# A hybrid state-space and short-convolution stage with its small operations in another order

## The edit

It reorders the program of each engine in the hybrid stage, with the order of marks to match. Every operation keeps its operands, except that the normed meta tokens are written in two halves and the input marks u0 and u1 stand behind them. On TensorE the unit z 1 and the sum of squares go ahead of the meta transpose, the reciprocal's transpose ahead of z 2, the cumulative sums one half unit earlier (h = 2), the fourth group of decays at h = 10, and the transposed outputs of chunk 1 and the first decays of chunk 2 at h = 18. On ScalarE and VectorE sums, decays, state copies and additions, and the norm of the outputs move ahead of a weight split, of taps or of a reciprocal.

```diff
--- before.py
+++ after.py
@@ -1552,22 +1552,22 @@
         ZU, XU, SU, WU, EU = 0, 4, 12, 24, 32
         N6 = 3 * LAYERS
         W_ORDER = (4, 5, 6, 7, 0, 1, 2, 3)
-        QM = Marks(sem("hybrid_pe"), ["stat", "meta_t", "sum0", "rs_t", "dt_t", "dt", "tok0", "cum", "s0", "tok1", "l10", "l11", "l12",
+        QM = Marks(sem("hybrid_pe"), ["stat", "sum0", "meta_t", "rs_t", "dt_t", "dt", "tok0", "cum", "s0", "tok1", "l10", "l11", "l12",
                                       "sc_stat0", "l13", "y1", "s1", "sc_stat1", "tok2", "f1", "l20", "l21", "l22", "l23", "sc_stat2",
                                       "y2", "sc_stat3", "f2", "out0", "out1", "out2",
                                       "x_t0", "x_t1", "router", "counts", "position_b"])
         BM = Marks(sem("hybrid_act"), ["m_std", "wdt_h", "std", "m_n", "uh0", "uh1", "z0", "std0", "xg", "z1"]
                    + [x for j in range(8) for x in [f"x{j}"] + (["dtt"] if j == 0 else [f"xs{j - 1}"])
                       + (["dt_exp", "a_exp"] if j == 4 else [])]
-                   + ["gc0", "xs7", "tok0", "decays", "sq0", "gc1", "tok1", "lt10", "lt11", "lt12", "sc_std0", "sq1", "lt13",
-                      "sch0", "gc2", "sc_std1", "sq2", "tok2", "ystd1", "sch1", "gc3", "uhy1", "lt20", "lt21", "lt22", "lt23",
-                      "sc_std2", "sq3", "sch2", "sc_std3", "ystd2", "sch3", "uhy2"]
+                   + ["gc0", "xs7", "tok0", "decays", "sq0", "gc1", "tok1", "lt10", "lt11", "lt12", "lt13", "sc_std0", "sq1",
+                      "sch0", "gc2", "sc_std1", "ystd1", "tok2", "sq2", "sch1", "uhy1", "gc3", "lt20", "lt21", "lt22", "lt23",
+                      "sc_std2", "sq3", "sch2", "ystd2", "sc_std3", "sch3", "uhy2"]
                    + ["xt0", "ss", "u_std", "xt1", "g_exp", "t_exp"])
         EM = Marks(sem("hybrid_dve"), ["m_r", "wdt_l", "rs", "u0", "u1", "rs_t", "ul0", "ul1", "rstd0"]
                    + [x for j in range(8) for x in [f"x{j}"] + (["dt_raw", "dt_abs"] if j == 1 else []) + (["dt_r"] if j == 5 else [])]
-                   + ["xdt0", "h0", "cums", "sc0", "state0", "xdt1", "h1", "mt10", "mt11", "mt12", "sc1", "scn0", "sc_low0", "mt13",
-                      "yo1", "yt1", "h2", "state1", "sc2", "scn1", "sc_low1", "yn1", "xdt2", "uly1", "h3", "mt20", "mt21", "mt22", "mt23",
-                      "sc3", "scn2", "sc_low2", "yo2", "yt2", "yz2", "scn3", "yn2", "sc_low3", "uly2"]
+                   + ["xdt0", "cums", "h0", "sc0", "state0", "xdt1", "h1", "mt10", "mt11", "mt12", "mt13", "sc1", "scn0", "sc_low0",
+                      "yo1", "yt1", "h2", "state1", "yn1", "xdt2", "sc2", "scn1", "sc_low1", "uly1", "h3", "mt20", "mt21", "mt22", "mt23",
+                      "sc3", "yo2", "yt2", "yz2", "scn2", "sc_low2", "yn2", "scn3", "sc_low3", "uly2"]
                    + ["logits_t", "ss_sum", "group", "g_sub", "plan", "position", "t_sub", "comb"])
         HM = Marks(sem("hybrid_pool"), ["res", "dt_s", "dA", "xdec0", "xdec1", "xd1", "sdec", "yz1", "xd2"])
         TOK_B = (4, 5)
@@ -1639,21 +1639,21 @@
             for k in range(KT):
                 mm = pe.matmul(psum[:, 6, 0:T], GFE[:, k:k + 1].to_broadcast([P, P]), TMP[:, k, SEQ], start=(k == 0), stop=(k == KT - 1))
             mm.then_inc(QM.sem, QM.inc("stat"))
-            pe.wait_ge(BM.sem, BM.at("m_n"))
-            for k in range(KT):
-                mm = pe.transpose(psum[:, 4, k * META:k * META + META], METAN[0:META, k * P:k * P + P], K[0:META, 0:META])
-            mm.then_inc(QM.sem, QM.inc("meta_t"))
             z_unit(1)
             pe.wait_ge(summed, N6 + 1)
             for k in range(2):
                 mm = pe.matmul(psum[:, 5, 0:T], K[:, K_ONE], FOLD[:, k, :], start=(k == 0), stop=(k == 1))
             mm.then_inc(QM.sem, QM.inc("sum0"))
-            z_unit(2)
+            pe.wait_ge(BM.sem, BM.at("m_n"))
+            for k in range(KT):
+                mm = pe.transpose(psum[:, 4, k * META:k * META + META], METAN[0:META, k * P:k * P + P], K[0:META, 0:META])
+            mm.then_inc(QM.sem, QM.inc("meta_t"))
             pe.wait_ge(EM.sem, EM.at("rs"))
             for n in range(2):
                 mm = pe.matmul(psum[:, 7, n:n + 1], RSTD[0:1, META + n * P:META + n * P + P], K[0:1, K_ONE][:, 0:1],
                                start=(n == 0), stop=True, skip_group_check=True)
             mm.then_inc(QM.sem, QM.inc("rs_t"))
+            z_unit(2)
             z_unit(3)
 
             def wide_unit(c, dst):
@@ -1754,7 +1754,7 @@
                     pe.wait_ge(EM.sem, EM.at("x7"))
                     pe.wait_ge(BM.sem, BM.at("xs5"))
                     tokens(0)
-                elif h == 3:
+                elif h == 2:
                     pe.wait_ge(HM.sem, HM.at("dA"))
                     for n, (c0, w) in enumerate(CHUNKS):
                         pe.matmul(psum[0:w, 7, n * 16:n * 16 + 16], K[0:w, K_TRI][:, 0:w], DTX[0:w, 2, n * 16:n * 16 + 16],
@@ -1774,7 +1774,7 @@
                     pe.wait_ge(BM.sem, BM.at("tok1"))
                     for gq in range(3):
                         decay_pairs(1, gq)
-                elif h == 11:
+                elif h == 10:
                     pe.wait_ge(BM.sem, BM.at("lt10"))
                     decay_pairs(1, 3)
                 elif h == 13:
@@ -1787,7 +1787,7 @@
                 elif h == 16:
                     pe.wait_ge(EM.sem, EM.at("state1"))
                     tokens(2)
-                elif h == 19:
+                elif h == 18:
                     pe.wait_ge(BM.sem, BM.at("tok2"))
                     features(1)
                     decay_pairs(2, 0)
@@ -1988,12 +1988,22 @@
                 j, kind = divmod(i, 3)
                 c, pair = SU + i, 2 * (i % 2)
                 if kind == 0:
+                    if i == 9:
+                        y_high(1)
                     act.wait_ge(unit_used, used(G2, c))
                     if j >= 2:
                         act.wait_ge(EM.sem, EM.at(f"scn{j - 2}"))
                     act.activation(SG[:, :, :], psum[:, pair:pair + 2, 0:TT], ACT.Copy).then_inc(BM.sem, BM.inc(f"gc{j}"))
                 if kind == 2 and j:
                     short_std(j - 1)
+                if i == 1:
+                    act.wait_ge(EM.sem, EM.at("cums"))
+                    act.activation(DTX[:, 4, :], DTX[:, 3, :], ACT.Exp, scale=-1.0)
+                    act.activation(DTX[:, 5, :], DTX[:, 5, :], ACT.Exp)
+                    act.activation(DTX[:, 6, :], DTX[:, 7, :], ACT.Exp).then_inc(BM.sem, BM.inc("decays"))
+                elif i == 8:
+                    y_std(1)
+                    tok_out(2)
                 if i < 9:
                     split_high(act, G2, c + 3)
                 else:
@@ -2003,23 +2013,12 @@
                 if i == 0:
                     silu_xs(7)
                     tok_out(0)
-                elif i == 1:
-                    act.wait_ge(EM.sem, EM.at("cums"))
-                    act.activation(DTX[:, 4, :], DTX[:, 3, :], ACT.Exp, scale=-1.0)
-                    act.activation(DTX[:, 5, :], DTX[:, 5, :], ACT.Exp)
-                    act.activation(DTX[:, 6, :], DTX[:, 7, :], ACT.Exp).then_inc(BM.sem, BM.inc("decays"))
                 elif i == 3:
                     tok_out(1)
                 elif i == 4:
-                    for gq in range(3):
+                    for gq in range(4):
                         decay_exp(1, gq)
-                elif i == 5:
-                    decay_exp(1, 3)
-                elif i == 8:
-                    tok_out(2)
-                    y_std(1)
                 elif i == 9:
-                    y_high(1)
                     act.wait_ge(QM.sem, QM.at("y1"))
                     decay_exp(2, 0)
                 elif i == 10:
@@ -2027,9 +2026,9 @@
                         decay_exp(2, gq)
                 if kind == 2 and j:
                     short_high(j - 1)
+            y_std(2)
             w_high(act, 3)
             short_std(3)
-            y_std(2)
             w_high(act, 4)
             short_high(3)
             w_high(act, 5)
@@ -2066,19 +2065,20 @@
             dve.tensor_tensor(WDTL[:, :, :], WDT[:, :, :], WDTH[:, :, :].bitcast(F32), ALU.subtract).then_inc(EM.sem, EM.inc("wdt_l"))
             dve.wait_ge(BM.sem, BM.at("std"))
             dve.reciprocal(RSTD[:, SEQ], STD[:, SEQ]).then_inc(EM.sem, EM.inc("rs"))
+            dve.drain()
+            split_low(dve, G2, 2)
+            for k in range(KT):
+                dve.scalar_tensor_tensor(out=UN[:, k, SEQ], in0=X[:, k, SEQ], scalar=GG[:, k:k + 1], in1=RSTD[:, SEQ],
+                                         op0=ALU.mult, op1=ALU.mult)
             dve.wait_ge(QM.sem, QM.at("meta_t"))
-            dve.tensor_tensor(UN[:, :, 0:META], psum[:, 4, 0:P].rearrange("p (k t) -> p k t", k=KT),
-                              GC[:, 56:64].unsqueeze(2).to_broadcast([P, KT, META]), ALU.mult)
-            dve.drain()
-            split_low(dve, G2, 2)
             for half in range(2):
```

(61 more changed lines are left out.)

## The program it belongs to

```python
def ssd_branch(z, xbc, dt_raw, conv_w, conv_b, dt_bias, A_log, D_skip, norm_g):
    xbc = jax.nn.silu(causal_dwconv(xbc, conv_w) + conv_b)
    ...
    dt = jax.nn.softplus((dt_raw + dt_bias).astype(jnp.float32))
    A = -jnp.exp(A_log.astype(jnp.float32))
    y = ssd_chunked(front_pad(xs), front_pad(dt), A, front_pad(Bm), front_pad(Cm))[:, META_PAD:]
    y = y + D_skip[:, None] * xs
    return group_rmsnorm(y * jax.nn.silu(z), norm_g, SSD_GROUPS)

# in ssd_chunked, for each chunk:
    A_cum = jnp.cumsum(dA, axis=-1)
    y_diag = einsum(C B^T, exp(A_cum differences), x * dt)
    states = einsum(B, exp(A_cum[-1] - A_cum), x * dt)
    state = exp(A_cum[-1]) * state + states
    y_off = einsum(C, state before the chunk, exp(A_cum))

def short_conv_branch(gate_b, gate_c, h, conv_w, norm_g):
    v = causal_dwconv(gate_c * h, conv_w)
    return group_rmsnorm(gate_b * v, norm_g, SC_GROUPS)

h = h + concatenate([y_ssd, y_sc], axis=-1) @ w_out
```

## Baseline

| | before |
|---|---|
| median of 3 runs | 1723.15 us (1721.31 to 1724.18) |
| the profiled execution's own time | 1723.96 us |
| its span | 1722.1 us |
| TensorE matmul busy | 1631.7 us (95%) |
| VectorE busy | 1143.6 us (66%) |
| ScalarE busy | 876.3 us (51%) |
| GpSimd busy | 121.9 us (7%) |

### One profiled run, no edit

How to read it: one execution, slowest core, us unless ns; L and a number is a source line. 1 busy time by engine, 2 the same in 40 slices (tenths; PEclk the granted TensorE clock), 3 DMA queues, 4 the chain that set the end, 5 groups by cost and what they waited for, 6 DMA issues and landing times.

```text
span 1722.1 us, 30497 instructions
## 1 busy us (share of the span) xinstructions
PE 1631.7 (95%) x11968; PEld 1512.0 (88%) x11968; DVE 1143.6 (66%) x1391; ACT 876.3 (51%) x1046; POOL 121.9 (7%) x89
## 2 busy tenths in 40 slices
PE   6999999989999999999998999999988979999996
PEld 6999978879999999987888999989888958778785
DVE  6655676666555655567666555677547678888887
ACT  5443534654443634453475434566425357667775
POOL 1000150010000100015001000112100000000000
PEclk9999999999999999999999999999989989999999
DMA  7756641136655566663124655545323749898993
GB/s 242 236 184 197 162 139 43 50 123 196 195 171 193 185 193 207 185 160 98 38 85 130 203 182 193 152 147 177 117 74 98 268 129 365 303 362 303 347 319 116
DMA packets 238218, 313.02 MB, mean 182 GB/s; under 512 B 51172, under 2 KB 176676, under 8 KB 238132
## 3 DMA queue, kind: packets, MB, share of 16 engines
q1 hardware_dynamic: 237520, 310.75, 55.7%
q10 hardware_dynamic: 612, 1.14, 0.2%
HBM read 310.82 MB, written 1.05 MB: 181 GB/s over the span
## 4 chain that ended last, share of the span: by engine, by line
issue 48%; PE 39%; DVE 4%; POOLq 3%; POOL 2%; ACT 1%; DVEq 1%; DMA 1%; SPq 0%; ACTq 0%
PE psum L416 6%; PE psum L418 6%; PE psum L417 6%; PE psum L2652 3%; PE psum L2651 3%; PE psum L2653 3%; PE psum L2674 2%; PE psum L2675 2%; PE psum L2676 2%; PE psum L2610 1%; POOL TMP L427 1%; POOLq L433 1%; POOLq L1518 1%; DVE unit_low L408 1%; POOL QCOS L1533 1%
## 5 line engine op out<-in xcount | busy, mean ns | idle before, releaser
L408 DVE TENSOR_TENSOR unit_low<-unit_raw,unit_high 128x2048 fp32r<-128x2048 f32 (+1 forms) x186 | 427.7, 2300 | 228.1 <-ACT unit_high L402 228.0
L416 PE MATMUL psum<-UH,unit_high 128*128 128x256 f32 x1888 | 541.8, 287 | 16.7 <-DVE UL L466 13.4
L417 PE MATMUL psum<-UL,unit_high 128*128 128x256 f32 x1888 | 534.9, 283 | 0.0
L418 PE MATMUL psum<-UH,unit_low 128*128 128x256 f32 x1888 | 534.6, 283 | 0.0
L402 ACT ACTIVATE unit_high<-unit_raw 128x2048 fp32r<-128x2048 f32 (+1 forms) x186 | 347.8, 1871 | 140.2 <-PE psum L418 140.1
L416 PEld LDWEIGHTS psum<-UH,unit_high 128*128 128x128 f32 x1888 | 361.2, 191 | 22.2 <-DVE UL L466 15.7
L418 PEld LDWEIGHTS psum<-UH,unit_low 128*128 128x128 f32 x1888 | 361.5, 191 | 0.0
L417 PEld LDWEIGHTS psum<-UL,unit_high 128*128 128x128 f32 x1888 | 360.0, 191 | 1.6 <-issue 1.4
L2394 DVE TENSOR_TENSOR unit_low<-unit_raw,unit_high 128x2048 fp32r<-128x2048 f32 x99 | 222.4, 2286 | 29.5 <-ACT unit_high L2390 29.3
L2390 ACT ACTIVATE unit_high<-unit_raw 128x2048 fp32r<-128x2048 f32 x99 | 184.7, 1916 | 14.7 <-PE psum L2676 8.7
L417 PE MATMUL psum<-HL,unit_high 128*128 128x256 f32 x640 | 178.9, 280 | 0.0
(11 more groups left out here) (490 smaller groups left out, 2530.1 us busy)
## 6 DMA issues: line engine op xcount, KB each, us to landing
unit_raw<-in_ffn_wg SPq DMA_DIRECT2D x44, 1024.0 KB
unit_raw<-in_ffn_wu SPq DMA_DIRECT2D x44, 1024.0 KB
unit_raw<-in_ffn_wd SPq DMA_DIRECT2D x44, 1024.0 KB
unit_raw<-in_w_in SPq DMA_DIRECT2D x36, 1024.0 KB
unit_raw<-in_expert_w_gate SPq DMA_DIRECT2D x34, 1024.0 KB, 7.3
unit_raw<-in_expert_w_up SPq DMA_DIRECT2D x33, 1024.0 KB, 7.7
unit_raw<-in_expert_w_down SPq DMA_DIRECT2D x32, 1024.0 KB, 7.2
unit_raw<-in_w_out SPq DMA_DIRECT2D x10, 1024.0 KB
```

The source lines that it names most:

```text
L408: dve.tensor_tensor(low[s][:, 0:w], raw[s][:, 0:w], high[s][:, 0:w].bitcast(F32), ALU.subtract).then_inc(unit_low, 1)
L416: pe.matmul(dst, wh, xh, start=start, stop=False, skip_group_check=True)
L417: pe.matmul(dst, wh, xl, start=False, stop=False, skip_group_check=True)
L418: return pe.matmul(dst, wl, xh, start=False, stop=stop, skip_group_check=True)
```

## On the chip

Change in run time: -1.3%.

| | before | changed |
|---|---|---|
| median of 4 runs | 1722.95 us (1721.31 to 1724.18) | 1698.87 us (1696.96 to 1700.85) |
| ratio | | 0.9865, 95% interval 0.9852 to 0.9877 |
| the profiled execution's own time | 1723.96 us | 1698.80 us |
| its span | 1722.1 us | 1697.0 us |
| TensorE matmul busy | 1631.7 us | 1619.1 us |

The kernel is 24 us faster. VectorE and ScalarE do the same work. TensorE is busy 12.6 us less with the same 11968 products, so part of the gain is that products run faster.

The account below looks back on a forecast made before the run. The prediction took TensorE to set the pace in the hybrid stage, stopping where operands come late. It summed 17 us of stops + 11 of clock - 3 at the end = 25 us, giving 1698 us, between 1689 and 1709.

Parts of the forecast that it names:

- five stops of together 17.0 us would go: TensorE's five longest hybrid-stage stops (5.2, 3.3, 3.0, 3.0, 2.5 us), waiting on late operands, were all to vanish: 17.0 us.
- each stop costs twice, with 11 us of clock to come back: Hybrid stage: granted clock averages 0.94, costing 16 us of 272; without the stops 11 us was counted as returning.
- each operand would be ready before TensorE comes for it: Hybrid stage: by the engines' order, all five late operands would be ready in time, so all 17.0 us was taken off.
- the end of the stage would lose 3 us: Last chunk's sums run ahead of a reciprocal; TensorE waits about 2.3 us longer at the fourth output unit: 3 us lost.
- the moved sums would make stops elsewhere and lead to 1728 us: Moved sums delay weight splits, causing as many stops elsewhere with lower clock, plus tail wait: about 1728 us; slower, chance 0.02.

## Looking back

### Why the prediction was right, and where two of its terms were off

The main cause: in the hybrid stage TensorE stood still in six places of 1.6 us and more for an operand that VectorE, ScalarE or GpSimd had behind other work, and after five of the six its next products ran for 4 to 10 us at a mean granted clock of 0.52 to 0.67 in place of 1.00. The new order takes all six away. In the stretch in which the change acts (272.0 us before, 246.3 us after, with the same 1795 products) TensorE's waits fall from 20.4 to 7.4 us, 13.0 us less. The other 12.7 of the 25.7 us are nearly all the same products run at a higher clock: their busy time fell by 12.6 us, and the mean granted clock of the stretch rose from 0.94 to 0.99. The kernel went from 1722.95 to 1698.87 us; 1698 us had been forecast.

**That five stops of together 17.0 us would go: right.** In the changed trace the waits for the normed outputs (5.2 us), for the decayed tokens (3.3), for the state addition (3.0) and for a z unit (2.5) are gone, and the wait for the pair weights ahead of the outputs of chunk 1 (3.0) as well. Moving the state addition and the normed outputs alone gave 13 us (10.0 to 16.5), and taking the fourth group of decays with the others alone gave 5.0 us (3.1 to 6.9), and 7.9 us in the execution that was traced. The removal of the 3.3 and 2.5 us stops was not run by itself.

**That each stop costs twice, with 11 us of clock to come back: right in kind, and shown by itself, but under-counted.** Up to the end of the short convolution's twelve units 15.0 us came back (rows below). Behind the 3.0 us stop for the pair weights the granted clock was 0.52 over 10.5 us, which is close to the 1.2 GHz level, and the 40 products of the outputs took 10.4 us. With 24 products that nothing reads laid into that stop, and every operand as late as before, the clock was 1.00 (2.4 GHz), the outputs took 5.6 us, and the kernel became 4 us faster (ratio 0.9979, 0.9967 to 0.9991). The Trainium skill, "TensorE: Matmul & The Clock Gate", section "What's actually happening", puts it as "the default state is throttled, and activity releases the throttle". The trace agrees: products without use in the stop held the clock at 1.00.

**That each operand would be ready before TensorE comes for it: true of the five, but another was late.** A new wait appeared, 1.9 us ahead of the states of chunk 1, for the sums of the outputs; the prediction had no term for it. TensorE ends the outputs earlier than before, and VectorE then still has a weight split ahead of the sums, which took 3.94 us in place of 2.29 (VectorE's timeline: start, duration, instruction, idle time before it and what ended it):

```profile
1247.11 3.94 DVE L408 TENSOR_TENSOR unit_low<-unit_raw,unit_high 128x2048 fp32r<-128x2048 f32 x1 [1.62 <-ACT unit_high L402]
1250.97 1.21 DVE L2141 TENSOR_TENSOR YTOK<-psum,DTX 128x1024 f32<-128x1024 f32 x1
```

It met this instruction of GpSimd, which scales the state and runs from 1247.00 to 1248.91 us:

```profile
1247.00 1.91 POOL L2332 TENSOR_TENSOR STATE<-STATE,DTX 128x1024 f32<-128x1024 f32 x1 [19.57 <-PE psum L1727]
```

In the kernel before, GpSimd's scaling of the state ran while VectorE was on its sums from PSUM, and they took their usual 1.2 us. With the fourth group of decays moved alone, both the 1.9 us wait and a split of 3.93 us beside GpSimd's scaling are there as well. That the two instructions collide is read from the traces; no run took the collision away. Had the split taken its usual 2.29 us, the wait would be about 0.3 us, by an estimate from these rows.

**That the end of the stage would lose 3 us: right in direction, half the size.** The new order sums the outputs of chunk 2 ahead of the 3.35 us reciprocal of a short-convolution group, and norms them ahead of the next weight low part. That brings forward the outputs, which nothing waits for so soon, and holds back the short groups, which the output projection reads first. TensorE waited 5.0 us at the fourth output unit where it had waited 1.4, so 3.6 us longer and not 2.3, and ran the 5.3 us behind it at a granted clock of 0.50. The end cost 6.0 us, 3.6 of stop and about 2.4 of clock. With the end alone put back to the old order the kernel took 1691.74 us and its end 50.5 us in place of 56.4, and the clock behind the wait, now 1.4 us again, was 1.00.

**The sum hit so closely because two errors met, which is luck.** Two rows each, before and then changed, show it: the stretch up to the end of the twelfth unit, and from there to the first residual addition (length, busy time of TensorE, its weight loads, VectorE, ScalarE and GpSimd, then granted clock, share of DMA and GB/s).

```profile
1108.03:1321.50 213.47, 194.84 (x1343) 183.71 (x1342) 137.74 (x161) 112.38 (x161) 33.77 (x33) 0.92 0.40 124
1108.25:1290.05 181.80, 179.80 (x1340) 170.96 (x1338) 137.26 (x161) 109.40 (x160) 32.80 (x33) 1.00 0.47 145
```

```profile
1321.50:1371.94 50.44, 48.66 (x401) 47.94 (x401) 34.47 (x33) 18.48 (x27) 0.00 (x0) 1.00 0.58 210
1290.05:1346.45 56.40, 51.06 (x402) 50.54 (x403) 34.94 (x35) 18.14 (x27) 0.00 (x0) 0.94 0.57 203
```

Up to the end of the twelfth unit the change gained 31.7 us where 28 had been counted. TensorE stood still 16.6 us less, against 17.0 counted: the 1.6 us wait for the meta transpose, which the sum left out, went with the others, and the 1.9 us wait for the sums came. It was busy 15.0 us less with the same products, against 11 counted. At the end the change lost 6.0 us where 3 had been counted. The one is +3.7, the other -3.0. Had only one of the two been off, the forecast would have missed by 3 to 4 us, still within the stated range of 1689 to 1709 us.

**That the moved sums would make stops elsewhere and lead to 1728 us** did not come about: in the stage of the changed kernel TensorE waited for no weight split, and its new stops of over 0.5 us are the 1.9 us for the sums and the 5.0 us at the end.

### What to carry to other kernels

Price a stop of the tensor engine as the wait and what the products behind it lose at the lower clock; here a 3.0 us stop cost 8 us of the stage, by the traces with and without it. Take small operations that TensorE waits for ahead of weight splits with slack, but ask for each which consumer comes first: the same kind of move that gained 31.7 us up to the twelfth unit lost 6.0 us at the end, where the first reader was the other branch. Where a stop can't be removed, products without use that fill it can give back the clock.

### What the runs showed of the hardware

The clock after a stop is not fixed. The same program with the same wait of 1.9 us ran on at 1.00 in one execution and at 0.76 over the following 7.1 us in another. In the trace of the kernel before, the 3.3 us stop was followed by 10.0 us at 0.67, the first 3.0 us stop by 10.5 us at 0.52, the second by 7.5 us at 0.60 and the 5.2 us stop by 5.6 us at 0.62; behind the 2.5 us stop 4.0 us ran at 0.62, and behind the 1.6 us stop 5.8 us at 1.00:

```profile
1133.00:1137.00 4.00, 3.98 (x11) 3.16 (x12) 4.00 (x3) 3.97 (x5) 0.00 (x0) 0.62 0.70 218
1117.20:1123.00 5.80, 5.80 (x31) 4.80 (x32) 5.01 (x8) 3.66 (x3) 0.00 (x0) 1.00 0.09 15
```

A VectorE subtraction of 128 x 2048 float32 with both inputs in SBUF takes 2.29 us alone, and 3.94 us when a GpSimd multiplication of 1.91 us runs in its time, 1.65 us more; in the kernel before one takes 3.82 us when it meets GpSimd's operations on 128 x 1024 (first a split alone, then this one, then what GpSimd did):

```profile
1248.21 2.29 DVE L408 TENSOR_TENSOR unit_low<-unit_raw,unit_high 128x2048 fp32r<-128x2048 f32 x1 [1.32 <-ACT unit_high L402]
1237.70 3.82 DVE L408 TENSOR_TENSOR unit_low<-unit_raw,unit_high 128x2048 fp32r<-128x2048 f32 x1 [1.21 <-ACT unit_high L402]
1237.47 1.90 POOL L2324 TENSOR_TENSOR XTOK<-XTOK,ROWS 128x1024 f32<-128x1024 f32 x1
```

The Trainium skill, "SBUF — State Buffer", section "Who interferes with whom", states that a VectorE instruction with two SBUF inputs contends with a GpSimd instruction that reads SBUF. The two cases agree: what is lost, 1.65 and 1.53 us, is most of the 1.91 and 1.90 us of GpSimd's instruction.
